# Norm stage of a decoder layer: weight row second in the queue, constants and first value and gate weights loaded late, silu products on GpSimd

**Profile.** How to read it: one execution, slowest core, us unless ns; L and a number is a source line. 1 busy time by engine, 2 the same in 40 slices (tenths; PEclk the granted TensorE clock), 3 DMA queues, 4 the chain that set the end, 5 groups by cost and what they waited for, 6 DMA issues and landing times.

```text
span 1938.8 us, 43299 instructions; the slowest of 8 cores (1918.0 to 1938.8 us)
## 1 busy us (share of the span) xinstructions
PE 1835.9 (95%) x14635; PEld 1153.8 (60%) x14818; DVE 850.3 (44%) x1614; ACT 1009.1 (52%) x1631; POOL 503.8 (26%) x861
## 2 busy tenths in 40 slices
PE   3699999999999999999999999999999999999998
PEld 3577777867676767666666766444444444444443
DVE  5867777754544444444444453211145030312216
ACT  5676666657676767677766766212134203021134
POOL 2256665620201010111110101222202505143240
PEclk9799999999999999999999999999999999999999
DMA  9722431310101010101010010322286622222004
GB/s 252 205 33 38 79 60 30 54 27 7 24 8 21 8 24 8 24 7 21 10 21 10 5 26 15 64 44 44 34 192 144 97 35 44 44 44 44 1 12 163
DMA packets 103523, 97.96 MB, mean 51 GB/s; under 512 B 74936, under 2 KB 75704, under 8 KB 103184
## 3 DMA queue, kind: packets, MB, share of 16 engines
q0 software_dynamic: 22528, 41.74, 14.0%
q1 hardware_dynamic: 80784, 53.44, 10.7%
HBM read 111.97 MB, written 8.39 MB: 62 GB/s over the span
## 4 chain that ended last, share of the span: by engine, by line
PE 87%; DVE 5%; issue 3%; DMA 3%; ACT 1%; SPq 0%; POOL 0%; DVEq 0%; ACTq 0%; POOLq 0%
PE psum L1443 12%; PE psum L1298 12%; PE psum L1455 11%; PE psum L1071 11%; PE psum L1049 11%; PE psum L676 6%; PE psum L673 5%; PE psum L795 5%; PE psum L482 4%; PE psum L1369 3%; PE psum L678 3%; PE psum L812 2%; DMA big<-xl 2%; DMA big<-big 1%; PE psum L1082 1%
## 5 line engine op out<-in xcount | busy, mean ns | idle before, releaser
L1117 ACT ACTIVATE big<-psum 128x1024 bf16<-128x1024 f32 (+3 forms) x640 | 561.8, 895 | 217.9 <-PE psum L1049 138.3
L1071 PE MATMUL psum<-big 128*128 128x129 bf16 x4096 | 331.5, 220 | 0.0
L1071 PEld LDWEIGHTS psum<-big 128*128 128x128 bf16 x4096 | 274.2, 98 | 89.0 <-issue 0.6
L1049 PE MATMUL psum<-big 128*128 128x512 bf16 (+3 forms) x1160 | 313.8, 344 | 11.4 <-ACT big L1117 2.8
L1466 ACT ACTIVATE big<-psum 128x512 f32<-128x512 f32 x128 | 76.4, 597 | 313.4 <-PE psum L1443 304.2
L1492 DVE TENSOR_TENSOR big<-psum,big 128x512 f32<-128x512 f32 x128 | 88.4, 691 | 339.7 <-PE psum L1455 339.7
L1016 POOL TENSOR_SCALAR_AFFINE_SELECT big<-big 128x256 bf16<-128x256 bf16 x128 | 55.7, 435 | 695.5 <-ACT big L1117 695.5
L1443 PE MATMUL psum<-big 128*128 128x512 bf16 x1004 | 225.4, 385 | 1.1
L1298 PE MATMUL psum<-big 128*128 128x512 bf16 x1008 | 223.2, 381 | 0.9
L1455 PE MATMUL psum<-big 128*128 128x512 bf16 x1003 | 220.6, 379 | 1.1
L1418 POOL TENSOR_TENSOR big<-big 128x512 bf16<-128x512 f32 x128 | 133.5, 1044 | 204.0 <-ACT big L1466 203.9
(11 more groups left out here) (141 smaller groups left out, 2184.6 us busy)
## 6 DMA issues: line engine op xcount, KB each, us to landing
big<-xl SPq DMA_DIRECT2D x48, 512.0 KB, 9.6
big<-w POOLq DMA_DIRECT2D x8, 2048.0 KB, 17.3
big<-w_blk POOLq DMA_DIRECT2D x48, 256.0 KB, 6.4
out<-big SPq DMA_DIRECT2D x16, 512.0 KB, 2.6
big<-w_vo POOLq DMA_DIRECT2D x8, 512.0 KB, 11.5
big<-w_am POOLq DMA_DIRECT2D x16, 256.0 KB, 8.3
big<-big SPq DMA_TRANSPOSE x172, 2.4
big<-vb SPq DMA_DIRECT2D x5, 512.0 KB, 9.5
```

Source lines behind the costliest of these rows:

```text
L1049: ins = e.matmul(bk[:, c0:512], lhsT=KTx[:, i * 128:(i + 1) * 128], rhs=QTx[:, m * 512 + c0:(m + 1) * 512], start=True, stop=True)
L1071: ins = e.matmul(oreg(a, u), lhsT=Pb[T % 3][:, a, u * 128:(u + 1) * 128], rhs=Vg[:, i, 0:129], start=(i == 0 and (u == u0 or (u == 3 and a ...
L1117: t_e.on(e.activation(out=Pb[T % 3][:, :, c0:512], in_=psum[:, 2 * (T % 2):2 * (T % 2) + 2, c0:512], func=AF.Exp, scale=0.125))
```

**Old kernel.**

| | us |
|---|---|
| median of 3 runs | 1928.94 (1928.31 to 1929.44) |
| span of the profiled execution, slowest core (4) | 1938.8 |
| spans of the 8 cores | 1918.0 to 1938.8 |
| PE busy, whole span | 1835.9 (95%) |
| DVE, ACT, POOL busy, whole span | 850.3, 1009.1, 503.8 |
| DVE busy in 10 to 20, 20 to 30, 30 to 40 | 4.12, 6.16, 7.11 |
| DVE busy in 40 to 50, 50 to 60, 60 to 70, 70 to 80 | 9.58, 9.33, 9.79, 9.21 |
| PE busy in 110 to 120 and in 130 to 140 | 10.00, 10.00 |
| DMA share in 10 to 60 | 0.97 to 1.02 |

**Reference program.**

```python
def reference(x, ...):                       # x: (4, 4096, 1024) float32, one layer
    h = rms_norm(x, norm_mix_g)
    proj = h @ w_in
    da_q, da_k, da_v, ml_q, ml_k, ml_v, ml_if, ml_o, mg = split(proj)
    a_out = diff_attention(da_q, da_k, da_v, lam, lam_init, da_norm_g)   # 8 heads
    # lam_full = exp(sum(lam[0]*lam[1])) - exp(sum(lam[2]*lam[3])) + lam_init
    qk = silu(causal_conv(concat([ml_q, ml_k]), conv_w, conv_b))         # 4 taps
    ml_qc, ml_kc = split(qk)
    m_out = mlstm(ml_qc, ml_kc, ml_v, ml_if + b_gates, ml_o, ml_norm_g)  # 4 heads, chunkwise
    g_a, g_m = split(sigmoid(mg + b_merge))
    x = x + (g_a * (a_out @ w_branch_a) + g_m * (m_out @ w_branch_m)) @ w_out
    x = x + square(relu(rms_norm(x, norm_mlp_g) @ w_ff1)) @ w_ff2
    return rms_norm(x, norm_final_g)
```

**Change tried.** The weight row becomes the second DMA of SP's queue, ahead of the first full tile. The constants get semaphores of their own: `pp` stays behind tile 3, the lambda row moves behind tile 16, `onesf` and `trif` behind tile 26, and the gate bias from tile 24 to tile 28. The first value and gate weights (`load_vo(e, 0)`) are issued by POOL behind root 27 instead of root 9. The sums for lambda move from tile 7 to 28, its exponential from 9 to 29, the rest of it from 11 to 32. The first seven silu products run on POOL instead of DVE; POOL issues the second head's weights behind them.

```diff
--- before.py
+++ after.py
@@ -160,6 +160,8 @@
     gA_ld = sig('gA_ld')
     gB_ld = sig('gB_ld')
     cst_sp = sig('cst_sp')
+    cst_pp = sig('cst_pp')
+    cst_lm = sig('cst_lm')
     cst_id = sig('cst_id')
     cst_tr = sig('cst_tr')
 
@@ -206,20 +208,22 @@
                 x_ld[n % 8].on(e.dma_start(out=xin[n % 8], in_=xl1[n - 1]), 16)
 
         ld(0)
+        gA_ld.on(e.dma_start(out=gbcA, in_=vb[:, VB_MIX:VB_MIX + 1024].partition_broadcast(128)), 16)
         ld(1)
-        gA_ld.on(e.dma_start(out=gbcA, in_=vb[:, VB_MIX:VB_MIX + 1024].partition_broadcast(128)), 16)
         ld(2)
         ld(3)
-        cst_sp.on(e.dma_start(out=pp, in_=ppd), 16)
-        cst_sp.on(e.dma_start(out=trif, in_=cst[:, 128:256]), 16)
-        cst_sp.on(e.dma_start(out=onesf, in_=cst[:, 256:384]), 16)
-        cst_sp.on(e.dma_start(out=lamb, in_=vb[:, VB_LAM:VB_LAM + 256].partition_broadcast(128)), 16)
+        cst_pp.on(e.dma_start(out=pp, in_=ppd), 16)
         for n in range(4, NJ):
             if n >= 8:
                 e.wait_ge(n_sq.h, n - 7)
                 e.wait_ge(n_hb.h, n - 7)
             ld(n)
-            if n == 24:
+            if n == 16:
+                cst_lm.on(e.dma_start(out=lamb, in_=vb[:, VB_LAM:VB_LAM + 256].partition_broadcast(128)), 16)
+            if n == 26:
+                cst_sp.on(e.dma_start(out=onesf, in_=cst[:, 256:384]), 16)
+                cst_sp.on(e.dma_start(out=trif, in_=cst[:, 128:256]), 16)
+            if n == 28:
                 bg_ld.on(e.dma_start(out=bg, in_=vb[:, VB_BG:VB_BG + 8].partition_broadcast(128)), 16)
         gB_ld.on(e.dma_start(out=gbcB, in_=vb[:, VB_MLG:VB_MLG + 1024].partition_broadcast(128)), 16)
 
@@ -243,8 +247,13 @@
             root(n, 2, 128)
             if n == 1:
                 load_qk(e, 0)
-            if n == 9:
+            if n == 27:
                 load_vo(e, 0)
+            g = (n - 15) // 4
+            if n >= 15 and n % 4 == 3 and g < NLEAD:
+                silu(e, g)
+        for g in range((NJ - 1 - 15) // 4 + 1, NLEAD):
+            silu(e, g)
 
     def norm_act(e):
         def copy_out(n):
@@ -259,7 +268,7 @@
                 if n >= 2:
                     e.wait_ge(n_sq.h, n - 1)
                 n_sq.on(e.activation(out=junk[n % 2][0:r, :], in_=xin[n % 8][0:r, :], func=AF.Square, accum_out=scs[0:r, n:n + 1]))
-            if n == 9:
+            if n == 29:
                 e.wait_ge(lam_d.h, 2)
                 lam_e.on(e.activation(out=small[:, 3:5], in_=small[:, 0:2], func=AF.Exp))
             copy_out(n - 4)
@@ -281,7 +290,7 @@
                 n_cpv.on(e.tensor_copy(out=hT[:, :, n - 1, 4:132], in_=tbank(n).rearrange("p (k t) -> p k t", k=8)))
 
         def lam_sums():
-            e.wait_ge(cst_sp.h, 64)
+            e.wait_ge(cst_lm.h, 16)
             v_self.on(e.tensor_tensor(out=lamb[:, 0:64], in0=lamb[:, 0:64], in1=lamb[:, 64:128], op=ALU.mult))
             c = v_self.on(e.tensor_tensor(out=lamb[:, 128:192], in0=lamb[:, 128:192], in1=lamb[:, 192:256], op=ALU.mult))
             e.wait_ge(v_self.h, c)
@@ -293,6 +302,8 @@
             v_self.on(e.scalar_tensor_tensor(out=small[:, 2:3], in0=small[:, 4:5], scalar=-LAM_INIT, in1=small[:, 3:4],
                                              op0=ALU.add, op1=ALU.subtract))
             e.wait_ge(cst_tr.h, 16)
+            e.wait_ge(cst_sp.h, 32)
+            e.wait_ge(cst_pp.h, 16)
             v_self.on(e.tensor_copy(out=mask2[:, 0, :], in_=trib))
             v_self.on(e.tensor_scalar(out=mask2[:, 1, :], in0=onesf, scalar1=fe, scalar2=None, op0=ALU.mult))
 
@@ -308,16 +319,13 @@
                 n_hb.on(e.scalar_tensor_tensor(out=hb[n % 4][0:r, :], in0=xin[n % 8][0:r, :], scalar=scr0[0:r, n:n + 1],
                                                in1=gbcA[0:r, :], op0=ALU.mult, op1=ALU.mult))
             copy_out(n - 2)
-            if n == 7:
+            if n == 28:
                 lam_sums()
-            if n == 11:
+            if n == 32:
                 lam_full()
             g = (n - 10) // 4
             if n >= 10 and n % 4 == 2 and g < NLEAD:
                 conv(e, g)
-            g = (n - 13) // 4
-            if n >= 13 and n % 4 == 1 and g < NLEAD:
-                silu(e, g)
 
     def norm_pe(e):
         def gates(n):
```

**Forecast.** The norm stage waits for x tiles to about 40 us, then VectorE bounds it; TensorE is busy behind. Gains 8.6 us less 4.5 lost give 4.1, rounded up a little for freer DMA queues: 1924.5 us, range 1919 to 1930.

**Effect.** Change in run time: +0.18%.

| | before | changed |
|---|---|---|
| median of 20 runs, us | 1929.36 | 1933.38 |
| ratio to before | | 1.0018, 95% interval 1.0011 to 1.0025 |
| span of the profiled execution, slowest core, us | 1938.8 (core 4) | 1933.9 (core 7) |

The kernel became slower by 0.18%, about 3.5 us. The ratios leave out executions in which the cores of one half of the chip ran at a lower granted clock for a while, and as the profile before shows the same (its cores 4 to 7 have a granted clock of 0.81 in several stretches behind 190 us), its longer span says nothing, and behind the norm stage only its cores 0 to 3 are compared.

The account below looks back on a forecast made before the run.

Parts of the forecast that it names:

- the earlier start: Front of the norm stage: fourth tile 6.7 us behind the third, constants and query/key weights between; moving constants gains 4 us.
- the silu products: Norm stage: VectorE loses seven products of 552 ns, six of them where it is busy, a gain of 3.3 us.
- 1.3 us at the end: End of the norm stage: VectorE no longer waits 0.77 us for the sigmoid and does the seventh product before the gate sums.
- the late lambda work: Late norm stage: lambda's sums behind tile 28 and its exponential between sigmoids cost 4.5 us of new VectorE idle time.
- the part behind the stage: After the gate sums begin at 95.38 us: TensorE busy almost without a break, so no change of its own was priced.
- The loss, taken for 4.5 us: Tiles 28 to 30: sums 0.7 us, table load 1283 ns, exponential, copy 1.0, square 1.06, power step 0.8; VectorE idles 4.5.
- What the stage gains or loses goes to the end.: From norm stage to kernel end: net 4.1 us gained in the stage shortens the kernel, TensorE being busy behind it.
- The rival that the prediction named: Start of the recurrence: head 1's weights, 3 MB issued at about 93 us, delay key transposes 6 us; 1933 us, slower 0.1.

**Why the prediction was wrong.**

The forecast was 1924.5 us, faster by 0.2%; the kernel became slower, ratio 1.0018 (1.0011 to 1.0025), about 3.5 us.

**The main cause** of the loss is the place of lambda's exponential. In the changed kernel ScalarE must wait at tile 29 for the sums that VectorE makes behind tile 28, and it still owes the square of tile 30, which the next root needs. VectorE then stands idle for 5.27 us, and the stretch from tile 27 to 29 takes 10.2 us (mean of the cores) instead of 3.4. With lambda's sums and exponential put late in the kernel before and nothing else changed, that stretch took 8.7 us, the norm stage ended 4.6 us later and the ratio was 1.0023 (1.0013 to 1.0034). With lambda's row, sums and exponential put back to the front of the changed kernel, the stage ended 2.5 us earlier and the ratio was 1.0005 (0.9994 to 1.0016); its interval still touches that of the changed kernel. Over the stage of the changed kernel the sum is: 4.2 us won by tile 27, 6.8 lost between 27 and 29, 1.2 won from there to the gate sums, so 1.4 us later than before. The other 2 us of the 3.5 lie behind the stage (below).

**Which steps failed.** In the terms of the forecast, read from the mean starts of one profile each: the earlier start, taken for 4 us, brought 3.7 (4.2 at tile 27, less 0.5 from the products); the silu products, taken for 3.3 us and 1.3 us at the end, brought 0.1 in all, and this is the term that was most mis-sized; the late lambda work, taken for a loss of 4.5 us, cost 5.3; the part behind the stage, taken for unchanged, cost 2.0. That is -3.5 us where the forecast had 4.1 gained.

**The earlier start, taken for 4 us.** The prediction read it from one core, where the fourth tile came 6.7 us behind the third, and gave it to the constants and their 512-byte rows. Four of the eight cores had that gap and four had not. In the mean tile 3 was scaled 1.7 us earlier and tile 27 4.2 us. But the new load order with lambda's row and sums left at the front brought 0.3 us at tile 3 and nothing at tile 27 or at the end of the stage. Most of the gain was lambda leaving the front: with its row, sums and exponential put back there in the changed kernel, tile 27 came 3.3 of the 4.2 us later again. The row shows at tile 3 (18.3 to 18.6 us with the row late, 19.8 to 20.9 with it early), the sums between tiles 7 and 9 (3.9 us, with the sums between them 5.6). What was left, 0.9 us, is shared by the products, the late value and gate weights and the constants; the late weights were not tested alone. That the 4 us fitted the sum is luck: the cause was another, and the cause matters, as the gain and the loss hang on the same move.

**The silu products, 3.3 us in the stage and 1.3 us at its end.** The end is about confirmed: 29 to the gate sums takes 14.2 us instead of 15.4. The 3.3 us is not: compared with the changed kernel with its products back on VectorE, tile 27 came 0.5 us earlier, and 27 to 29 took 10.2 us instead of 8.7. In sum the move was worth 0.1 us, within what a profile can tell. What the forecast left out is that a scaling beside a product on GpSimd is slower: two take up to 3.9 us instead of 2.48, one up to 2.73 instead of 1.28, and a product up to 1.85 us instead of 1.0. The Trainium skill, page "SBUF — State Buffer", section "SBUF: two separate sides", has a rule for this: VectorE and GpSimd share a pair of ports, the one that starts first has it for its whole instruction, and a VectorE operation with two inputs in SBUF is among those that are blocked, against a GpSimd operation that reads SBUF. The trace agrees that they slow each other: the scaling reads the tile and the weight row from SBUF, the product reads SBUF too, and a pair of scalings beside a product at tiles 27 and 28 lost 0.7 to 1.5 us. That one waits for exactly one instruction of the other is not shown.

**The loss, taken for 4.5 us.** Its mechanism was forecast step by step and was there; its size was not. With lambda late alone the stretch from tile 27 to 29 grew by 5.3 us, and the products on GpSimd added the other 1.5 to make 6.8. The prediction priced the chain from the sums to the root and then took off a little for overlap that does not exist: ScalarE, GpSimd and VectorE each waited for the one before. The Trainium skill, page "ScalarE: Activation LUTs", section "What ACT_TABLE_LOAD costs", gives 1283 ns for the load and a drain of about 1380 ns with every switch. Here the load took 1283 ns, and the function behind it started 0.02 us after its end; no drain is seen.

**"What the stage gains or loses goes to the end."** By the means of the cores the stage ended 1.4 us later; the kernel lost 3.5. This step failed as well: the part behind the stage did not keep its length. The change took 19 instructions out of VectorE's program, and about every 128th instruction of VectorE and of ScalarE starts 0.35 us late. When the count shifts, other operations get that delay, and some of them are what TensorE waits for. Two idle waits in the kernel before, nothing else, gave 1.0011 (1.0001 to 1.0020) and a fall of the granted clock near 610 us on all eight cores; 19 idle waits in the changed kernel, which bring its count back to that of before, brought the attention stage of a core without such a fall from 796.1 back to 795.2 us. With lambda late alone, where the count is that of before, the step held: 4.6 us later at the end of the stage and 4.4 us by the ratio. With lambda early again, where the count is that of the changed kernel, 2.0 us more were lost behind the stage, as in the changed kernel. Each of these remainders carries about 2 us of doubt from its ratio. What share of the remaining 2 us the shift is can't be said to the tenth: the first loads alone shift the stage by over 1 us between executions, and falls of the clock at 205, 283 and 405 us come and go from core to core.

**The rival that the prediction named,** head 1's weights meeting the first key transposes, did not happen. They were issued at 97.3 us and are 1.5 MB (two loads of 512 KB and two of 256 KB), not 3 MB; and the 1933 us given for it does not come out of the forecast's own terms, by which 6 us of delay make 1930.8. The first fourteen steps of the recurrence start at the same distances from its first as before (4.89 us for the first step, 65.12 us after fourteen), but for one step that is 0.35 us late and catches up. That the measured time lies near 1933 is chance.

**What to carry to other kernels.**

Work that an in-order engine must wait for belongs where the engine owes nobody anything: before moving a small operation to a "free" place, follow the next instruction on that engine and ask who waits for it. Read a start-up gap on all cores before giving it a price and a cause, and look what else moves with the thing that is moved. When a change is worth less than 0.2%, compare stages behind it instruction by instruction: shifting the count of instructions alone moved this kernel by up to 0.1%. And what a busy engine is rid of is not its gain as it stands: first look how long its own work takes beside the engine that now does the moved part.

**What the runs showed of the hardware.**

- On VectorE and ScalarE every 128th recorded instruction (remainder 59) starts about 0.35 us late when the engine would otherwise go on at once: 0.42 us between starts instead of 0.07 on VectorE. The records of the instruction loads show packets of 8192 bytes for queue 14, which would be 64 bytes for each of 128 instructions; that the delay is the fetch of the next block is likely and was not shown. The Trainium skill, page "Runtime: NRT & Kernel Launch", section "Instruction fetch mechanics", tells of blocks of 16 KiB, or 256 instructions, whose cost is mostly hidden; the delay measured here comes twice as often and is not hidden where TensorE waits for the engine.
- A wait of TensorE that grew from 1.88 to 2.22 us near 610 us was followed by a fall of the granted clock from 1.00 to 0.50 on 23 of the 24 cores of three profiles, a wait of 1.88 us at the same place by none on the 24 cores of three others. On core 3 the attention stage took 798.9 us with the two idle waits, with falls at 402 and 611 us, and 795.0 before, with none.
- Moving a float32 product of 384 columns from VectorE (552 ns) to GpSimd (1.0 us alone, 1145 ns in the mean) took VectorE's scalings from 1280 to 1370 ns in the mean and single ones to 2.73 us; between tiles 9 and 29 nothing of what was freed was left.
